# DeltaNet in a two-layer hybrid block: scaled values and query-key products computed in four quadrants of TensorE, with one PSUM bank per chunk

## What was changed

Four things change. The 16 matmuls of `u` and the 8 of queries-times-state and of `D_QK`-times-`D_VN` write to another place: chunk c has bank 2 + 3c (or 3 + 3c), heads 0 and 1 its partitions 0 to 63, heads 2 and 3 its partitions 64 to 127, and direction d its columns 256d to 256d + 255. The heads are issued in the order 0, 2, 1, 3. So the 64x64 matmuls of L1600 and L1639 run over four quadrants (input chunk by output half), where they used two. The accumulation of `w` times the state onto `u` is given up: VectorE copies `u` out in four copies of 64 x 512 ahead of step 0 (signal `d_uve`, which TensorE awaits before L1621), and the read-out L2920 becomes an addition. The read-out into `osum` is made in four pieces of 64 x 256 for each direction in place of one of 128 x 512.

```diff
+        D_VN2 = v3(RX[:, 4096:5120], 2)
+        BY_HALF = (0, 2, 1, 3)
+        def chunk_bank(b, c, d, y):
+            return v3(B[b + 3 * c][CH[y], 256 * d:256 * (d + 1)], DNH // 2)
...
                     for x in range(2):
-                        for h in range(DNH):
+                        for h in BY_HALF:
                             for d in range(2):
-                                r = CH[d ^ x]
-                                last = mm(B[2 + 3 * d][r, h * P:(h + 1) * P], D_U[d][r, h], D_VU[d][r, h], start=h == 0, stop=False)
+                                c = d ^ x
+                                last = mm(chunk_bank(2, c, d, h // 2)[:, h % 2], D_U[d][CH[c], h], D_VU[d][CH[c], h], start=True, stop=True)
...
                         wait(pe, "d_uwe", layer, 2 * pair + 2)
+                        wait(pe, "d_uve", layer, pair + 1)
...
-                                last = mm(B[2 + 3 * d][r, h * P:(h + 1) * P], D_KW[d][:, h, r], state[:, d, h], start=False, stop=h == DNH - 1)
+                                last = mm(B[2 + 3 * d][r, h * P:(h + 1) * P], D_KW[d][:, h, r], state[:, d, h], start=True, stop=True)
...
-                        for h in range(DNH):
+                        for h in BY_HALF:
                             for d in range(2):
-                                r = rows_of[d]
-                                last = mm(B[3 + 3 * d][r, h * P:(h + 1) * P], D_QEG[d][:, h, r], state[:, d, h], start=h == 0, stop=False)
+                                c = d ^ step
+                                last = mm(chunk_bank(3, c, d, h // 2)[:, h % 2], D_QEG[d][:, h, CH[c]], state[:, d, h], start=h % 2 == 0, stop=False)
...
-                        for h in range(DNH):
+                        for h in BY_HALF:
                             for d in range(2):
-                                r = rows_of[d]
-                                last = mm(B[3 + 3 * d][r, h * P:(h + 1) * P], D_QK[d][r, h], D_VN[d][r, h], start=False, stop=h == DNH - 1)
+                                c = d ^ step
+                                last = mm(chunk_bank(3, c, d, h // 2)[:, h % 2], D_QK[d][CH[c], h], D_VN[d][CH[c], h], start=False, stop=h % 2 == 1)
...
-                        wait(dve, "d_uvk", layer, 2 * pair + 1)
+                        if step == 0:
+                            wait(dve, "d_uvk", layer, 2 * pair + 1)
+                            for c in range(2):
+                                for y in range(2):
+                                    last = v.tensor_copy(D_VN2[CH[c], :, 256 * y:256 * (y + 1)], v3(B[2 + 3 * c][CH[y], :], 2))
+                            note(last, "d_uve", layer, pair + 1)
...
-                            last = v.tensor_copy(D_VN[d][r], v3(B[2 + 3 * d][r, :], 4))
+                            last = v.tensor_tensor(D_VN[d][r], v3(B[2 + 3 * d][r, :], 4), D_VN[d][r], ALU.add)
...
-                        if pair == 1 or (pair == 0 and d == 0):
-                            ins = v.tensor_copy(osum[:, t], B[3 + 3 * d][:, :])
-                        else:
-                            ins = v.tensor_tensor(osum[:, t], B[3 + 3 * d][:, :], osum[:, t], ALU.add)
+                        for c in range(2):
+                            for y in range(2):
+                                out = v3(osum[CH[c], t, 256 * y:256 * (y + 1)], DNH // 2)
+                                if pair == 1 or (pair == 0 and d == 0):
+                                    ins = v.tensor_copy(out, chunk_bank(3, c, d, y))
+                                else:
+                                    ins = v.tensor_tensor(out, chunk_bank(3, c, d, y), out, ALU.add)
                         note(ins, "s_or", layer, 2 * pair + d + 1)
```

More of the change, by code:

```diff
@@ L137 @@
            d_x=9, d_d0=6, d_e=12, d_pool=6, d_m=6, d_mt=3, d_t1=3, d_ct=30, d_w=15, d_we=30,
-           d_tt=15, d_uu=15, d_u=30, d_t=30, d_uvk=6, d_uwe=6, d_kd=6,
+           d_tt=15, d_uu=15, d_u=30, d_t=30, d_uvk=6, d_uve=3, d_uwe=6, d_kd=6,
            s_ws=12, s_vn=6, s_z=6, s_st=6, s_o=6, s_or=6,
@@ L1611, in _ @@
                         n = 2 * pair + step
-                        rows_of = [CH[step], CH[1 - step]]
                         wait(pe, "d_uwe", layer, 2 * pair + 2)
+                        wait(pe, "d_uve", layer, pair + 1)
                         if step:
@@ L1619, in _ @@
                             for d in range(2):
-                                r = rows_of[d]
-                                last = mm(B[2 + 3 * d][r, h * P:(h + 1) * P], D_KW[d][:, h, r], state[:, d, h], start=False, stop=h == DNH - 1)
+                                r = CH[d ^ step]
+                                last = mm(B[2 + 3 * d][r, h * P:(h + 1) * P], D_KW[d][:, h, r], state[:, d, h], start=True, stop=True)
                         last.then_inc(S["s_ws"], 1)
                         wait(pe, "d_kd", layer, 2 * pair + 2)
-                        for h in range(DNH):
+                        for h in BY_HALF:
                             for d in range(2):
-                                r = rows_of[d]
-                                last = mm(B[3 + 3 * d][r, h * P:(h + 1) * P], D_QEG[d][:, h, r], state[:, d, h], start=h == 0, stop=False)
+                                c = d ^ step
+                                last = mm(chunk_bank(3, c, d, h // 2)[:, h % 2], D_QEG[d][:, h, CH[c]], state[:, d, h], start=h % 2 == 0, stop=False)
                         last.then_inc(S["s_ws"], 1)
```

## What the kernel has to compute

```python
u = einsum('nbhij,nbhje->nbhie', t_inv, vc * bc[..., None])            # scaled values, solved
w = einsum('nbhij,nbhjd->nbhid', t_inv, kb * exp(gc)[..., None])
qk = einsum('nbhid,nbhjd->nbhij', qc, kc) * decay
def step(state, inp):
    v_new = u_i - einsum('bhcd,bhde->bhce', w_i, state)
    o_i = einsum('bhcd,bhde->bhce', q_i * exp(g_i)[..., None], state) + einsum('bhij,bhje->bhie', qk_i, v_new)
    k_dec = k_i * exp(g_last[..., None] - g_i)[..., None]
    state = state * exp(g_last)[..., None, None] + einsum('bhcd,bhce->bhde', k_dec, v_new)
```

## The kernel as it stood

| what | value |
|---|---|
| median of 3 runs | 1769.26 us (1768.55 to 1769.38) |
| profiled execution | 1771.56 us |
| its span, first to last instruction | 1769.7 us |
| TensorE busy | 1706.1 us, 96% of the span |
| VectorE busy | 1029.9 us, 58% |
| ScalarE busy | 798.3 us, 45% |
| GpSimd busy | 264.5 us, 15% |
| mean granted TensorE clock | 0.992 |

### Its profile

The page is one execution under the profiler, slowest core; times in us unless marked ns, Lnnn a source line. Parts: engine busy times, 40 slices in busy tenths (PEclk is TensorE's granted clock), DMA queues, the critical chain, the costliest instruction groups (busy, mean ns, idle before and its releaser), DMA issues.

```text
span 1769.7 us, 32535 instructions
## 1 busy us (share of the span) xinstructions
PE 1706.1 (96%) x14139; PEld 1450.2 (82%) x14139; DVE 1029.9 (58%) x1386; ACT 798.3 (45%) x1111; POOL 264.5 (15%) x232
## 2 busy tenths in 40 slices
PE   6999999999999999999999999999999999998997
PEld 4899788889988999987999788889978665557885
DVE  2867555447645344335966646546739644436887
ACT  3346732236344233225356632236446534336775
POOL 2620033232000000003510133240003000000001
PEclk9999999999999999999999999999999999999999
DMA  9662152214752434338542053116748999989994
GB/s 363 200 243 81 49 228 73 97 50 167 261 179 96 143 111 126 143 118 307 180 151 96 36 193 106 65 50 225 269 148 290 383 357 335 373 311 392 376 381 187
DMA packets 175255, 351.04 MB, mean 198 GB/s; under 512 B 5225, under 2 KB 60545, under 8 KB 174608
## 3 DMA queue, kind: packets, MB, share of 16 engines
q1 hardware_dynamic: 170880, 334.50, 52.8%
q0 software_dynamic: 4240, 14.56, 2.3%
HBM read 320.46 MB, written 28.58 MB: 197 GB/s over the span
## 4 chain that ended last, share of the span: by engine, by line
PE 81%; DMA 7%; DVE 4%; ACT 4%; issue 3%; POOL 1%; SPq 0%; POOLq 0%; DVEq 0%; ACTq 0%
PE bank L1256 7%; PE bank L1258 5%; PE bank L1257 5%; PE bank L1885 4%; PE bank L1738 4%; PE bank L1736 3%; PE bank L1737 3%; PE bank L1296 3%; PE bank L1854 3%; PE bank L1298 3%; PE bank L1297 3%; PE bank L1857 3%; PE bank L1855 3%; PE bank L1169 2%; DMA ring<-in_moe_w_up 2%
## 5 line engine op out<-in xcount | busy, mean ns | idle before, releaser
L2044 ACT ACTIVATE ring_split<-ring 128x1024 fp32r<-128x1024 f32 (+2 forms) x85 | 119.3, 1429 | 170.4 <-DMA ring<-in_ffn_w_up 99.5
L1258 PE MATMUL bank<-hT_hi,ring_split 128*128 128x384 f32 x576 | 194.8, 338 | 0.0
L3050 DVE TENSOR_TENSOR ring_split<-ring,ring_split 128x2048 fp32r<-128x2048 f32 (+1 forms) x27 | 71.6, 2684 | 139.1 <-ACT ring_split L2044 139.1
L1256 PE MATMUL bank<-hT_hi,ring_split 128*128 128x384 f32 x384 | 141.8, 369 | 0.0
L1298 PE MATMUL bank<-ring_split,hT_hi 128*128 128x256 f32 x480 | 135.2, 282 | 0.0
L1257 PE MATMUL bank<-hT_lo,ring_split 128*128 128x384 f32 x384 | 129.3, 337 | 0.0
L841 DVE TENSOR_TENSOR ring_split<-ring,w_upper_a 128x2048 fp32r<-128x2048 f32 (+2 forms) x54 | 96.5, 1814 | 54.4 <-PE bank L1885 33.3
L1736 PE MATMUL bank<-hT_hi,ring_split 128*128 128x384 f32 x352 | 117.6, 334 | 1.5 <-DVE hT_lo L3035 1.5
L1738 PE MATMUL bank<-hT_hi,ring_split 128*128 128x384 f32 x352 | 118.8, 337 | 0.0
L1737 PE MATMUL bank<-hT_lo,ring_split 128*128 128x384 f32 x352 | 117.2, 333 | 0.0
L836 ACT ACTIVATE w_upper_a<-ring 128x2048 fp32r<-128x2048 f32 (+2 forms) x54 | 80.6, 1529 | 64.3 <-PE bank L1857 31.5
(11 more groups left out here) (474 smaller groups left out, 4347.0 us busy)
## 6 DMA issues: line engine op xcount, KB each, us to landing
ring<-in_w_in SPq DMA_DIRECT2D x28, 2048.0 KB, 9.1
ring<-in_ada_w SPq DMA_DIRECT2D x24, 2048.0 KB, 11.4
ring<-in_moe_w_down SPq DMA_DIRECT2D x18, 1536.0 KB, 10.1
ring<-in_moe_w_gate SPq DMA_DIRECT2D x26, 1024.0 KB, 8.4
ring<-in_moe_w_up SPq DMA_DIRECT2D x26, 1024.0 KB, 10.9
ring<-in_w_branch SPq DMA_DIRECT2D x8, 1536.0 KB, 8.0
ring<-in_ffn_w_gate SPq DMA_DIRECT2D x11, 1024.0 KB, 5.2
ring<-in_ffn_w_up SPq DMA_DIRECT2D x11, 1024.0 KB, 7.8
```

Of the source, the lines that this page charges most:

```text
L1256: mm(out, hi, hT_hi[:, k], start=k == 0, stop=False)
L1258: last = mm(out, lo, hT_hi[:, k], start=False, stop=k == KT - 1)
L2044: return go(out, in_, ACT.Copy)
```

## Measured

New time over old: 0.9938, so faster.

| | before | changed |
|---|---|---|
| median, 6 runs each | 1769.22 us | 1760.57 us (1756.35 to 1761.18) |
| ratio | | 0.9938, 95% interval 0.9922 to 0.9954 |
| span of the profiled execution | 1769.7 us | 1754.5 us |

The medians differ by 8.65 us; the forecast was 8.6, to 1760.7. The interval of the ratio goes from 8 to 14 us less, so the agreement to a tenth is luck; what can be judged more finely is the trace, block by block. The later runs were timed on other chips, each beside 11 or 31 executions of the kernel before, and their ratios refer to those.

What follows compares the result with a forecast made beforehand. TensorE's issue order was taken to bound the DeltaNet stretch. The terms -10.4 + 0.6 + 0.3 + 0.7 + 0.2 = -8.6 us took the median 1769.26 to 1760.7 us; range 1757.5 to 1767.

Steps and rivals of the forecast that it cites:

- The gain: At u (L1600) and D_QK (L1639), four quadrants halve the rounds, saving 0.87 and 0.43 us each, 10.4 us in all.
- The order of the queries: At L1627, two matmuls in a row for one output half cost 0.05 us a block, 0.6 us in all.
- The copies of `u`: Between L1600 and L1621, four VectorE copies mostly fit under fill; waits of 0.3 us in all, bounds 0 and 0.6.
- The boundary: Between pairs at L1560: 0.2 us wait for the longer read-out, 0.7 over four boundaries; L1516's wait stays 0.84.
- After the last pair: At the transposes L1169, the longer read-out delays TensorE by 0.1 us for each layer, 0.2 us in all.
- No more overlap at 128 columns: Rival: at L1600 and L1639 a four-quadrant round costs two rounds, no gain, about 1770 us; chance 0.08.
- Crossing copies: Rival: VectorE copies between partition halves cost more; 1770.4 us at twice the price, 1784 at three times; chance 0.07.
- The read-out of PSUM as the bottleneck: Skill rule against VectorE's longer read-outs: with none hidden they cost 29 us, ending at 1788; chance that of Crossing copies.
- Half the gain: Rival: experts' stream gives back layer 1's 4.3 us, or queries pay 2.6 and boundaries 1.5; 1763 to 1766 us; chance 0.17.

Runs made afterwards that it cites:

- the first two runs: Changed kernel with only u over four quadrants: ratio 0.9977; changed kernel with only the queries, D_QK and the read-out new: ratio 0.9991.
- Early GpSimd: Changed kernel with GpSimd's preparation of the next pair waiting for TensorE's s_o in place of VectorE's s_or: 1761.26 us, ratio 0.9945.

## Afterwards

### Why the prediction was right

**The gain.** 10.4 us was 6 x 0.87 + 12 x 0.43; it measured 6 x 0.86 + 12 x 0.42 = 5.2 + 5.0 = 10.2. The step that carried it, that a round costs the same with two quadrants or four at 128 columns and with accumulation as well, holds in every block with the new places and the order 0, 2, 1, 3. The traces of the first two runs show the two halves apart, and that they add up.

**The order of the queries.** 0.05 a block was chosen near the low end of 0 to 0.22, and 0.05 is what it was; the two runs that change the order show 0 and 0.49 on either side. That the choice hit it is luck. It rested on L1600's even rounds, and strict order gives even rounds there too, since the repeated quadrant opens a new round. The two cases named, 0.22 for no overtaking and 0 for separate queues, were both off: two in a row are overtaken, at 0.05, and four in a row cost two matmul times. The 0.05 itself isn't explained: in the trace the records of the two halves start 0.05 us apart from the second round on, in place of 0.01.

**The copies of `u`.** Cover of 0.3 and 0.8 us was right (13.8 us of waits in the run with twice the copies, 13.6 worked out). I had taken 0.3 us in all for GpSimd slowing the first copy; L1112's company slowed L2742 again (1.82 us) but not the copies out of PSUM, 2.79 for four, so this term was nothing. That an addition out of PSUM costs what a copy does was read from two additions in 1.42 us, which is 0.71 each and not 0.69; the new ones took 1.39 for two.

**The boundary.** This is the term that was mis-sized: 0.7 us in all, and 1.6 measured. The wait for `s_or`, 0.2, was right (0.19). Two things were missed. L1560 itself takes 0.10 longer after the wait, because its first weight load no longer runs beside the fill: it is so where the wait is, and not in the runs where the wait is moved. And the sentence that "the wait at L1516 stays at 0.84" failed, at 0.96: I had asked whether GpSimd's late operations would be ready in time for L1095, which they were, and not what they would run beside. Early GpSimd puts the wait back to 0.84.

**After the last pair** 0.2 was taken, and nothing is seen. The idle times of ScalarE and VectorE absorbed the longer read-out: the last three L2995 (now L3009) ran back to back, 1.90 us from 423.24, where one used to wait 1.39 us, and the transposes started on time (timeline of VectorE and of TensorE, the changed kernel, answering to the earlier trace rows).

```profile
406.44 3.49 DVE L2956 TENSOR_TENSOR oT<-bank,oT 64x256 f32<-64x256 f32 x8
...
423.24 1.90 DVE L3009 TENSOR_TENSOR oT<-oT,conv 128x512 f32<-128x512 f32 x3 [0.54 <-ACT conv L2163]
```

```profile
424.67 1.47 PE L1175 MATMUL bank<-cst,oT 128*128 128x128 f32 x12
```

By blocks the sum is -10.2 + 0.6 + 1.6 = -8.0 us, against -8.6 predicted, -8.65 between the medians, and an estimated -8.0 between the two profiled spans with the clock taken out. The range counted on executions of a kernel that differ by 0.8 us, as the first three did. The six in the table of the result differ by 8.6 for the kernel before, and 31 later ones by 14.1 (1763.54 to 1777.57), so the hit of the time says less than the blocks do.

**The rivals.** No more overlap at 128 columns: false, by L1606 and L1645. Crossing copies: false, 0.70 us each whether they cross or not. The read-out of PSUM as the bottleneck (the Trainium skill, "TensorEngine Tiling (Array Packing)", section "PSUM Bottleneck"): the read-out grew by what was worked out, and it didn't become the bottleneck: with the late operations behind it, it cost 1.6 of 10.2 us. The run with the copies made twice shows how near it was: 0.3 us of cover in the first pair, and all beyond it paid. Half the gain: false, the experts' stream moved forward with TensorE. From the start of layer 1's third pair (L1560 or L1566) to the end it takes 629.5 us before, and 624.1 and 627.1 in two traces of the changed kernel.

### What to carry to other kernels

Where small matmuls alternate between two quadrants, count the rounds, not the matmuls: places for four halve the rounds, and the cost to look for is in the read-out, which is cut into more pieces. The order in which they are issued matters less, as long as no more than two in a row go to the same place: 0.01 to 0.06 us a block here, where four in a row cost 0.49. Work out the cover of each new read-out from the fill behind it, and ask of every operation that becomes late not only who waits for it, but also which operation of another engine it will now run beside. A wait that is moved out of the way can leave the time as it is when another engine's start still hangs on the same signal.

### What was not expected of the hardware

- VectorE's fp32 operation from SBUF to SBUF of 128 x 256 went from 0.42 us to 0.54 and 0.80 with GpSimd's multiplication beside it for 0.26 and 0.52 us. One of 128 x 1024 (L2736, now L2742) takes 1.22 alone and 1.82 beside GpSimd's L1112, before and after, while eight read-outs of 64 x 256 out of PSUM kept their 3.49 us, and the four copies of 64 x 512 their 2.79.
- TensorE starts a matmul for a free quadrant ahead of earlier ones that wait for theirs: four records in the first round of `D_QK` with the heads in order. It doesn't look far: four in a row for one half of the output partitions hold up those for the other half by two matmul times (1.36 us a block); two in a row cost 0.05, alternating ones nothing.
- A wait ahead of a block costs more than its length: the first weight load can't start under the work before it, and the block's first matmul shows 0.38 us in place of 0.27.
- Single executions of one kernel differ by several microseconds with the mean granted clock: the changed kernel's span was 1754.5 us at 0.996 and 1758.0 at 0.994.
